# Prompt attention of a hybrid decoder step: its own stage taken out, its tiles placed inside the mixing and expert stage

### What does this kernel compute?

```python
def sb_attend(q, k, v, bias, pos_q, pos_k):
    z = (jnp.einsum('bqhd,bkhd->bhqk', q.astype(F32), k.astype(F32)) * SB_SCALE
         + bias.astype(F32)[None, :, None, None])
    mask = pos_k[None, :] < pos_q[:, None]
    sp = jnp.where(mask, jax.nn.softplus(z), 0.0)
    after = lax.cumsum(sp, axis=3, reverse=True) - sp
    w = jnp.where(mask, jnp.exp(jax.nn.log_sigmoid(z) - after), 0.0)
    return jnp.einsum('bhqk,bkhd->bqhd', w, v.astype(F32))

def peer_block(h, w_pq, sub_keys, expert_u, expert_v):
    ...
    gate = jax.nn.softmax(sc, axis=-1)
    act = jax.nn.gelu(jnp.einsum('nd,nhkd->nhk', h.astype(F32), expert_u[e].astype(F32)), approximate=False)
    return jnp.einsum('nhk,nhkd->nd', gate * act, expert_v[e].astype(F32))
```

### What does the change do?

`sb_prompt` is gone. The projection stage writes the queries turned (channels on the partitions) and scaled, turns the keys on TensorE and stores both. In `stream` the attention of a group of blocks runs ahead of its output projection: that of group 0 before the first step, that of groups 1, 2 and 3 in steps 0 to 2, 8 to 14 and 24 to 33, in 13, 9 and 8 slots a step. A slot works on several tiles at once, each at another point of its way. There are 16, 32, 56 and 72 tiles, and 6 slots more than tiles in each group (22, 38, 62 and 78 slots), with 128, 256, 384 and 256 query columns at most. On VectorE a step's slots stand behind its 16 dot products and ahead of its weights. The scale and the bias of the logits leave VectorE: the bias is added on ScalarE. The ring has 13 tiles instead of 14, the weights of the score matmuls share memory with the attention's tiles and are loaded after a group's attention, and the scores are made later, 4, 2 and 1 heads a step instead of 2, 1 and 1. The sample block moves from step 48 to step 56.

```diff
-R_TILES = 14
+R_TILES = 13
-SAMPLE_AFTER = 6 * PEER_HEADS
-SAMPLE_ROUTE_STEP = 40
+SAMPLE_AFTER = 7 * PEER_HEADS
+SAMPLE_ROUTE_STEP = 46
...
-    for g, (first, gap, score_from, per_step) in {1: (0, 2, 4, 2), 2: (8, 2, 14, 1), 3: (24, 2, 30, 1)}.items():
+    plan = {1: (0, 3, 3, 6, 4), 2: (8, 7, 15, 20, 2), 3: (24, 10, 34, 38, 1)}
+    for g, (first, steps, scale_from, score_from, per_step) in plan.items():
+        slots = range(-ATT_LEAD, len(attention_tiles(g)) + ATT_TRAIL)
+        each = -(-len(slots) // steps)
+        for n, t in enumerate(slots):
+            attend.setdefault(first + n // each, []).append((g, t))
...
+def attention_tiles(g):
+
+    top = attention_blocks(g)[-1]
+    return [(pair, kb, s) for pair in range(SB_HEADS // 2) for kb in range(top, -2, -1) for s in range(2)]
```

VectorE, with the new function that `dots` calls:

```diff
+                slots = ATTEND.get(k, ())
                 for s in range(K):
                     dot(row_u(k, s), h[b % 2][:, :], act_in[k % 2][:, s:s + 1])
                 dve.drain().then_inc(dots_ready, 1)
+                for g, t in slots:
+                    attend(g, t)
+
+            def attend(g, t):
...
+                if 0 <= t + 2 < NT:
+                    T, diagonal, s, nk, lo = place(t + 2)
+                    dve.wait_ge(z_ready, T + 1)
+                    if T >= 4:
+                        dve.wait_ge(soft_used, T - 3)
+                    nc.vector.tensor_scalar(soft_t[T % 4][0:nk, lo:W], z_t[T % 4][0:nk, lo:W], Z_CAP, None, ALU.min).then_inc(cap_ready, 1)
+                if 0 <= t + 1 < NT:
+                    T, diagonal, s, nk, lo = place(t + 1)
+                    dve.wait_ge(log_ready, T + 1)
+                    out = soft_t[T % 4]
+                    ins = nc.vector.tensor_tensor(out[0:nk, lo:W], out[0:nk, lo:W], z_t[T % 4][0:nk, lo:W], ALU.max)
...
+                if 0 <= t < NT:
+                    T, diagonal, s, nk, lo = place(t)
+                    dve.wait_ge(run_ready, T + 1)
+                    if T >= 3:
+                        dve.wait_ge(wt_used, T - 2)
+                    out = wt_t[T % 3]
+                    ins = nc.vector.tensor_tensor(out[0:nk, lo:W], z_t[T % 4][0:nk, lo:W], ps_m[0:nk, s * 512 + lo:s * 512 + W], ALU.subtract)
```

TensorE and ScalarE do their share of the same slots (TensorE: both triangular sums, the values and the logits, in the order below), ahead of the scores and of the step's sum of v rows:

```diff
                 if k in MIX:
                     mix(MIX[k])
+                for g, t in ATTEND.get(k, ()):
+                    attend(g, t)
                 for g, hd in SCORE.get(k, ()):
                     score_head(g, hd, k)
...
+                if 0 <= t < NT:
+                    T, pc, kb, s, nk, lo = place(t)
+                    pe.wait_ge(soft_ready, T + 1)
...
+                    nc.tensor.matmul(ps_m[0:nk, s * 512 + lo:s * 512 + W], incl[0:nk, 0:nk], soft_t[T % 4][0:nk, lo:W], start=(kb == top), stop=True,
+                                     skip_group_check=True).then_inc(run_ready, 1)
```

The stages:

```diff
-    stages = (project_and_decode, sb_prompt, hgrn, stream)
+    stages = (project_and_decode, hgrn, stream)
```

More of the change, by code:

```diff
@@ L422, in project_and_decode @@
     last = N_PROMPT - (NB - 1) * P
-    units = [(w, b) for w in range(NW) for b in range(NB)]
-    AFTER_AT = {35 + 11 * s: s for s in range(NS)}
-    VALUES_AT = {40 + 11 * s: s for s in range(NS)}
+    QT_ROWS = ROWS // 3
+    units = []
+    for i, c0 in enumerate(COL_ORDER):
+        if c0 < Q_SB + SB_WIDTH:
+            units += [("turned", i, c, r) for r in range(3) for c in range(2)] + [("sample", i, 0, 0)]
+        else:
+            units += [("rows", i, b, 0) for b in range(NB)]
+    needs = [{"turned": 3 * u[3] + 2, "sample": NB - 1, "rows": NB - 1}[u[0]] for u in units]
+    last_of = {u[1]: n for n, u in enumerate(units)}
+    first_of = {u[1]: n for n, u in reversed(list(enumerate(units)))}
+    is_key = lambda n: units[n][0] == "rows" and K_SB <= COL_ORDER[units[n][1]] < K_SB + SB_WIDTH
+    key_units = [n for n in range(len(units)) if is_key(n)]
+    KEY_I = COL_ORDER.index(K_SB)
+    AFTER_AT = {31 + 11 * s: s for s in range(NS)}
+    VALUES_AT = {36 + 11 * s: s for s in range(NS)}
     tile_k = lambda s, g: GROUPS * (2 * s - 1 if s > 0 else 0) + g
@@ L431, in project_and_decode @@
         sem = ctx.enter_context(stage_semaphores(nc, "pd_"))
-        x = [sb(f"x{u}", [P, D]) for u in range(XR)]
+        x_all = sb("x", [P, XR * D])
+        x = [x_all[:, u * D:(u + 1) * D] for u in range(XR)]
+        keysT = x_all[:, 0:2 * ROWS].rearrange("p (c t) -> p c t", c=2)
+        q_rows = sb("q_rows", [NS, SB_WIDTH])
         xnT = sb("xnT", [P, DC, ROWS])
@@ L455, in project_and_decode @@
         ps_t = [pb(f"ps_t{h}", [P, 512]) for h in range(2)]
-        ps = [pb(f"ps{k}", [P, W]) for k in range(NPS)]
+        ps = [pb(f"ps{k}", [P, 512]) for k in range(NPS)]
         ps_after, ps_o = pb("ps_after", [P, 512]), pb("ps_o", [P, 512])
@@ L464, in project_and_decode @@
         ps_ready, ps_used = sem("ps_ready"), sem("ps_used")
+        k_copied, kT_ready, kT_used, kT_stored = sem("k_copied"), [sem(f"kT_ready{h}") for h in range(2)], [sem(f"kT_used{h}") for h in range(2)], sem("kT_stored")
         stage_stored, q_stored, rows_out = [sem(f"stage_stored{j}") for j in range(2)], sem("q_stored"), sem("rows_out")
@@ L614, in projected @@
             def projected(n):
-                i, b = units[n]
+                kind, i, a, r = units[n]
                 j = i % 2
-                if b == 0 and i >= 2:
+                if n == first_of[i] and i >= 2:
                     act.wait_ge(stage_stored[j], 16 * (i // 2))
+                    if i in (KEY_I + 2, KEY_I + 3):
+                        act.wait_ge(kT_stored, 16 * (i - KEY_I - 1))
                 act.wait_ge(ps_ready, n + 1)
-                nc.scalar.copy(stage[j][:, b, :], ps[n % NPS][:, :]).then_inc(ps_used, 1)
+                if kind == "turned":
+                    nc.scalar.activation(stage[j][:, :, :].rearrange("p b c -> p (b c)").rearrange("p (c t) -> p c t", c=2)[:, a, r * QT_ROWS:(r + 1) * QT_ROWS],
+                                         ps[n % NPS][:, 0:QT_ROWS], ACT.Copy, scale=SB_SCALE).then_inc(ps_used, 1)
+                elif kind == "sample":
+                    nc.scalar.copy(q_rows[:, i * W:(i + 1) * W], ps[n % NPS][0:NS, 0:W]).then_inc(ps_used, 1)
+                else:
+                    nc.scalar.copy(stage[j][:, a, :], ps[n % NPS][:, 0:W]).then_inc(ps_used, 1)
@@ new lines, in projected @@
+                if is_key(n):
+                    act.drain().then_inc(k_copied, 1)
+                if n == last_of[i]:
+                    act.drain()
+                    c0 = COL_ORDER[i]
+                    if kind == "sample":
+                        act.dma_start(scr["qT"][2 * i:2 * i + 2].rearrange("c p t -> p c t"),
+                                      stage[j][:, :, :].rearrange("p b c -> p (b c)").rearrange("p (c t) -> p c t", c=2)).then_inc(stage_stored[j], 16)
+                        if i == 1:
+                            act.dma_start(proj[SAMPLE0:SAMPLE0 + NS, Q_SB:Q_SB + SB_WIDTH], q_rows[:, :]).then_inc(q_stored, 16)
+                    else:
+                        act.dma_start(proj[0:ROWS, c0:c0 + W].rearrange("(b p) c -> p b c", p=P), stage[j][:, :, :]).then_inc(stage_stored[j], 16)
@@ new lines, in turned_keys @@
+            def turned_keys(m):
+                i, b = units[key_units[m]][1:3]
+                h = m % 2
+                act.wait_ge(kT_ready[h], m // 2 + 1)
+                if m == 0:
+                    for u in range(XR):
+                        act.wait_ge(xn_stored[u], 16 * (NB // XR))
+                if m == NB:
+                    act.wait_ge(kT_stored, 16)
+                nc.scalar.copy(keysT[:, :, b * P:(b + 1) * P], ps_t[h][:, 0:2 * P].rearrange("p (c t) -> p c t", c=2)).then_inc(kT_used[h], 1)
@@ L678, in project, with turn_keys @@
                 for c in range(DC):
-                    ins = nc.tensor.matmul(ps[n % NPS][:, :], xnT[:, c, b * P:(b + 1) * P], w[i % 2][:, c, :],
-                                           start=(c == 0), stop=(c == DC - 1))
+                    if kind == "turned":
+                        ins = nc.tensor.matmul(ps[n % NPS][:, 0:QT_ROWS], w[i % 2][:, c, a * P:(a + 1) * P], xnT[:, c, r * QT_ROWS:(r + 1) * QT_ROWS],
+                                               start=(c == 0), stop=(c == DC - 1))
+                    elif kind == "sample":
+                        ins = nc.tensor.matmul(ps[n % NPS][0:NS, 0:W], xnT[:, c, SAMPLE0:SAMPLE0 + NS], w[i % 2][:, c, :],
+                                               start=(c == 0), stop=(c == DC - 1))
+                    else:
+                        ins = nc.tensor.matmul(ps[n % NPS][:, 0:W], xnT[:, c, a * P:(a + 1) * P], w[i % 2][:, c, :],
+                                               start=(c == 0), stop=(c == DC - 1))
                 ins.then_inc(ps_ready, 1)
-                if b == NB - 1:
+                if n == last_of[i]:
                     pe.drain().then_inc(w_used, 1)
+            def turn_keys(m):
+                i, b = units[key_units[m]][1:3]
```

(92 more changed lines are left out.)

453 lines of the change are left out of this document (154 added, 299 removed).

### What did one profiled run look like?

How to read it: one execution, slowest core, us unless ns; L and a number is a source line. 1 busy time by engine, 2 the same in 40 slices (tenths; PEclk the granted TensorE clock), 3 DMA queues, 4 the chain that set the end, 5 groups by cost and what they waited for, 6 DMA issues and landing times.

```text
span 4721.5 us, 47062 instructions
## 1 busy us (share of the span) xinstructions
PE 3067.6 (65%) x13125; PEld 1752.4 (37%) x13125; DVE 3084.7 (65%) x7430; ACT 700.4 (15%) x1505; POOL 2308.7 (49%) x2284
## 2 busy tenths in 40 slices
PE   6997968888299756676667664666664334444444
PEld 5775745555277643343223331223331111111111
DVE  4787535555511128767887777887777577777775
ACT  1110123443300102111111111111110000000000
POOL 0211100000000006767777777777777667777776
PEclk9999967777555558787878787887776767776677
DMA  5798720000000139999999999999999989999998
GB/s 219 270 386 342 289 62 20 20 20 21 26 6 6 41 134 376 408 386 400 387 410 410 401 408 394 382 409 404 403 406 398 324 332 409 377 409 409 378 409 349
DMA packets 419654, 1374.00 MB, mean 291 GB/s; under 512 B 43374, under 2 KB 124342, under 8 KB 407142
## 3 DMA queue, kind: packets, MB, share of 16 engines
q0 software_dynamic: 306432, 1216.48, 65.2%
q1 hardware_dynamic: 87302, 129.87, 8.1%
q10 hardware_dynamic: 25696, 25.11, 1.5%
HBM read 1324.97 MB, written 50.64 MB: 291 GB/s over the span
## 4 chain that ended last, share of the span: by engine, by line
POOL 26%; DMA 11%; issue 10%; PE 8%; DVE 7%; DVEq 1%; SPq 1%; ACT 1%; ACTq 0%; POOLq 0%; PEldq 0%; PEld 0%
POOL st_rows L1572 26%; DMA st_rows<-in_peer_u,st_expert 9%; PE st_ps_y L1804 3%; PE st_ps_s L1789 2%; PE st_ps_q L1752 2%; DVE st_rows L2026 1%; DMA st_rows<-in_peer_v,st_expert_v 1%; PE st_ps_m L1732 1%; DVE st_diag L1989 1%; DMA st_sc<-scr_score 0%; SPq L1488 0%; PE st_ps_t L1717 0%; PE st_ps_y L1819 0%; PE st_ps_s L1765 0%; SPq L1487 0%
## 5 line engine op out<-in xcount | busy, mean ns | idle before, releaser
L2026 DVE CUSTOM_DVE_ANT_0 st_rows<-st_rows,st_h 128x1024 f32<-128x1024 f32 x1024 | 1237.4, 1224 | 309.5 <-DMA st_rows<-in_peer_u,st_expert 267.5
L1572 POOL DMA_INDIRECT st_rows<-in_peer_u,st_expert x1024 | 1095.0, 1069 | 447.2 <-issue 306.8
L1572 POOL DMA_INDIRECT st_rows<-in_peer_v,st_expert_v x1024 | 1074.1, 1049 | 369.2 <-issue 299.8
L1804 PE MATMUL st_ps_y<-st_rows,st_diag 128*32 128x512 f32 x4096 | 1011.2, 728 | 238.8 <-DMA st_rows<-in_peer_v,st_expert_v 143.8
L1789 PE MATMUL st_ps_s<-st_weight,st_pick_tokens 128*128 128x16 f32 x512 | 117.6, 370 | 846.7 <-DVEq L2046 846.7
L1804 PEld LDWEIGHTS st_ps_y<-st_rows,st_diag 128*32 128x32 f32 x4096 | 205.1, 125 | 992.2 <-DMA st_rows<-in_peer_v,st_expert_v 623.1
L679 PE MATMUL pd_ps<-pd_w,pd_xnT 128*128 128x256 f32 x2016 | 452.9, 386 | 29.5 <-DMA pd_w<-in_w_in 21.4
L1789 PEld LDWEIGHTS st_ps_s<-st_weight,st_pick_tokens 128*128 128x128 f32 x512 | 110.8, 319 | 853.7 <-DVEq L2046 853.7
L679 PEld LDWEIGHTS pd_ps<-pd_w,pd_xnT 128*128 128x128 f32 x2016 | 386.6, 193 | 97.0 <-DMA pd_w<-in_w_in 22.2
L92 POOL MEMSET hg_ident<- 128x128 f32 x1 | 0.2, 205 | 526.3 <-POOLq L49 526.3
L1752 PE MATMUL st_ps_q<-st_hT,st_w_pq 128*128 128x128 f32 (+3 forms) x1024 | 247.1, 403 | 11.3 <-issue 6.7
(11 more groups left out here) (331 smaller groups left out, 4250.5 us busy)
## 6 DMA issues: line engine op xcount, KB each, us to landing
st_w_pq<-in_w_pq_heads SPq DMA_DIRECT2D x32, 1024.0 KB, 8.4
st_rows<-in_peer_u,st_expert POOLq DMA_INDIRECT x1024
st_rows<-in_peer_v,st_expert_v POOLq DMA_INDIRECT x1024
scr_proj<-pd_stage ACTq DMA_DIRECT2D x14, 1152.0 KB, 13.9
pd_w<-in_w_in SPq DMA_DIRECT2D x14, 1024.0 KB, 11.9
scr_score<-st_sc_out ACTq DMA_DIRECT2D x64, 130.0 KB
st_sc<-scr_score SPq DMA_DIRECT2D x64, 130.0 KB, 6.5
scr_xn<-pd_x SPq DMA_DIRECT2D x9, 512.0 KB, 3.6
```

The source lines that it names most:

```text
L1572: pool.indirect_dma_start(rows[n % R][:, :], None, src, bass.IndirectOffsetOnAxis(ap=idx, axis=0)).then_inc(row_loaded[n % R], 16)
L1804: ins = nc.tensor.matmul(ps_y[j * QUAD:(j + 1) * QUAD, c * 512:(c + 1) * 512], diag[k % 2][:, QS * j + q, :], rows[n % R][:, c * 512:(c + ...
L2026: nc.vector.tensor_tensor_reduce(out=rows[n % R][:, :], in0=rows[n % R][:, :], in1=hb, scale=1.0, scalar=0.0, op0=ALU.mult, op1=ALU.add, a ...
```

### What were the times without the change?

| | before |
|---|---|
| time, median of 3 | 4713.9 us (4711.62 to 4730.98) |
| the profiled execution | 4723.2 us, span 4721.5 us |
| TensorE busy, of the span | 3067.6 us (65%) |
| VectorE busy | 3084.7 us (65%) |
| ScalarE busy | 700.4 us (15%) |
| GpSimd busy | 2308.7 us (49%) |
| DMA in the window 2200 to 3000 us | share 1.02, 400 GB/s |
| VectorE in the same window | 634.27 us of 800 |
| TensorE in the same window | 534.42 us of 800, granted clock 0.80 |

### What did the forecast say?

TensorE was taken to pace the prompt attention and the slots, gathers narrowly the expert stage. The terms -524 + 355 + 25 + 20 + 35 = -89 us gave 4625 us, with a range of 4500 to 4735 us.

### Faster or slower?

Run time went up by 5.0%.

The changed kernel takes 4952.1 us (median of 9 runs, 4927.5 to 4966.9) against 4716.9 us (median of 10 runs): a ratio of 1.0495, 95% interval 1.0472 to 1.0519. It is slower by 5%. The profiled execution has a span of 4955.1 us, against 4721.5 us.

What follows compares the result with a forecast made beforehand.

Steps and rivals of the forecast that it cites:

- The forecast of faster: Whole kernel: 4625 us, range 4500 to 4735; faster by over 0.5% chance 0.74, within 0.5% 0.12, slower 0.14.
- The stage of its own gives 524 us: Prompt attention, alone on the chip from 638.79 to 1162.67 us before the change: removing it saves 524 us.
- turned keys and sample queries in the projection: Projection stage: turning the keys and handling sample queries there adds 20 us.
- The slots behind the dots run at TensorE's pace: Expert-stage steps with slots: TensorE, the slowest partner, sets the pace; VectorE mostly waits, the ring fills and gathers stop.
- 160 tiles cost 450 us in 20 steps: Slots of groups 1 to 3: 2.5 us a tile for groups 1 and 3, 3.4 for group 2, 450 us.
- the clock only as a way to a faster kernel: Slots in the expert stage: a higher granted TensorE clock makes them 2.2 us, time near 4520 us; no separate chance.
- The slack takes 96 us of it: Steps with slots: VectorE's 4.8 us wait before the dots in each of 20 steps absorbs 96 us of slot cost.
- 355 us were forecast: Steps with slots: 450 us of slots less 96 us of slack, growing steps from 45 to some 63 us each.
- Scores at four or two heads a step make TensorE late for its v rows: Expert-stage score matmuls: TensorE reaches its v rows late in six steps, adding 35 us.
- Group 0 ahead of the steps costs 25 us: Before the first expert step: about 40 us of attention, some 15 us hidden behind the weights' load, adding 25 us.
- The rival: slots at 3.8 us instead of 2.8 give 4785 us: Slots: waiting for each hand-over between three engines adds 160 us over 160 tiles, time about 4785 us; no separate chance.

### Why was the prediction wrong?

The main cause of the outcome is the order on VectorE. With the attention slots in one block behind the 16 dot products of a step, the kernel takes 4952 us, 5.0% more than before; with only the order on VectorE changed, so that the same slots stand between the dot products, it takes 4611 us, 2.45% less than before. That is 341 us for the order, where the loss is 235 us. The numbers inside it are of eight steps with eight slots each, out of the 20 steps with slots:

- A slot is four kinds of matmul on TensorE and about 1.1 us of VectorE work in between. In one block, VectorE waits 120 us in eight steps, 15 us a step, ahead of a slot's first operation; between the dot products it waits 1.8 us there in eight steps. The step takes 70.5 us in the one order and 50.7 us in the other.
- TensorE has nothing to do while the dot products run (20 us a step), and enters the slots at a granted clock of 0.50 (1.2 GHz), at which it stays. A steady slot of 256 columns takes 3.7 us. Kept busy with extra matmuls right up to the slots, TensorE runs them at 1.00 in 2.1 us each, and the block of eight shrinks from 26.0 to 16.8 us. With 98 such extra matmuls a step, which is pure additional work, the kernel took 4887 us and not 4952, though only some of the steps kept the high clock. The clock is about half of what the order costs: steps that had the high clock in their slots took 59 to 60 us, still 8 to 9 us more than with the slots between the dot products.
- The gathers stop. The ring of 13 tiles, which the gathered u and v rows share, is full of v rows that are not summed until the slots are done: the DMA share of such steps is 0.66 (0.93 with the slots between the dot products, 1.02 with no slots), and in the step looked at the DMA engines moved nothing for 16 us. The Trainium skill, "Trainium Kernel Development and Optimization", section Best Practices, says that consistent bubbles can mean that SBUF or PSUM ran out. The trace agrees: GpSimd waits 26 us a step for a ring tile to come free. That more tiles would help is not shown.

Point by point:

- *The forecast of faster (4625 us, 4500 to 4735 us; chance of slower 0.14).* Wrong in sign: 4952 us.
- *The stage of its own gives 524 us, and turned keys and sample queries in the projection take 20.* Right: the expert stage started 513 us earlier (its first transfer at 1168.0 instead of 1680.7 us), so 11 instead of 20 were paid.
- *The slots behind the dots run at TensorE's pace, with VectorE mostly waiting and the gathers stopped.* Right, and the runs bear it out. The prediction then priced this too low.
- *160 tiles cost 450 us in 20 steps: 2.5 us a tile at up to 256 columns, 3.4 at up to 384.* Too low by 56 us. The prices were scaled by width from the old stage, in which TensorE was busy 458 of 524 us at a mean clock of 0.75 (the 501 us read as its busy time count overlapping stretches of matmul records twice). Behind the dot products it ran the slots of the eight steps at 0.50, and eight of them took 25 to 26 us, 3.2 us each. All blocks together, from a step's last dot product to its last slot operation, are about 506 us. The prediction named the clock only as a way to a faster kernel; it did not ask what 20 us of idle time ahead of the slots would do to it.
- *The slack takes 96 us of it: VectorE waits 4.8 us a step for rows, and the slots fill that.* This is the step of the argument that failed. The wait is still there, 4.1 us a step, where the steps without slots have 5.4: the slots took 1.3 us of it and not 4.8. The prediction had itself said that the gathers stop during the slots, and these are the gathers that VectorE waits for next; but with the slots between the dot products and a DMA share of 0.93 the wait is 4.3 us too, so that this holds it up is argued and not shown. A new wait came on top, 3.7 us a step, for TensorE's spread of the experts (small matmuls that VectorE needs for its next piece of work), which stands behind the slots. With the slots left out of the steps the kernel took 4397 us: they cost 555 us, more than their blocks, where 355 us were forecast.
- *Scores at four or two heads a step make TensorE late for its v rows: 35 us.* Too low, and another wait. With no slots in the steps, putting output projections and scores back to the old steps took the time from 4397 to 4248 us (one run each), about 126 us without a wait for the samples' scores that varies from run to run. The trace of the changed kernel has VectorE waiting for the spread of the experts, which these matmuls stand ahead of in TensorE's order: 33.5 and 16.7 us in the two steps with four heads, 9 to 16.5 us in the four with two, and 9 to 11 us in steps with an output projection.
- *Group 0 ahead of the steps costs 25 us.* It was about 41: with the slots of the steps left out, the first step's weights came 472 us earlier than before, of 513 that the start of the stage gained. Whatever else changed ahead of that point is in the 41.
- *The rival: slots at 3.8 us instead of 2.8 give 4785 us, because hand-overs are waited for.* Steady slots of 3.7 us did come, but by TensorE's own work at the low clock, not by hand-overs: at full clock a slot with the same hand-overs took 2.1 us. The measured time lies above this sum too.

The terms measured: -513 for the stage, +41 for group 0, +126 to 149 for the dense schedule, +555 for the slots give 209 to 232 us, beside the 235 us measured. Of the 324 us between forecast and outcome, the slots are thus 200 (96 of slack that was counted off, 56 of price, and 48 on balance of waits that were not in the sum, less the little slack that was filled) and the dense schedule 91 to 114. The ring of 13 tiles is not among them: the kernel before took 1.0014 times as long with it (0.9999 to 1.0029); in the changed kernel its price was not run.

### What carries over to other kernels?

Work that passes between engines should be laid into a loop in small pieces between independent work of the same engine, not in one block: here the same 64 pieces cost VectorE 1.8 us of waiting instead of 120. Before counting an engine's waits as slack that new work may fill, ask what ends them: here it was transfers, and of 5.4 us a step the new work filled 1.3 us in one block and 1.1 us between the dot products. If a transfer needs a buffer that comes free only behind the new work, count the wait as staying. And look at what stands ahead of a small but urgent instruction in another engine's order (here the spread of the experts), since everything put there is paid as soon as it outlasts what the waiting engine has to do.

### What did the runs show of the hardware that was not expected?

- TensorE was busy 24.00 of the 26 us of a block of slots and the granted clock was 0.50 in all of it; the same instructions behind 22.15 us of unbroken matmuls had 1.00 throughout. In the run with 56 extra matmuls the 1.00 that they had reached was lost in 10.59 us of idle time between the first and the second slot. The Trainium skill, "TensorE: Matmul & The Clock Gate", Part 1, says that the throttled clock is the default and that activity releases it. The trace agrees for the unbroken matmuls. It does not for the slots, which stayed at 0.50 for 26 us though the records show TensorE nearly always busy; why is not shown here.
- With 98 extra matmuls the blocks of slots fell into two kinds, of 16.5 to 18.6 us at 0.84 to 1.00 and of 24.2 to 25.7 us at 0.52 to 0.58. The three blocks that had 1.00 to the end show no pause of TensorE. The three slow ones entered at 1.00 and have pauses of 3.03, 1.09 and 0.58 us in their first slots, ahead of 0.50 for the rest, in which TensorE was busy 19.80 of 19.80 us in one of them. That the pauses are the cause is not shown.
